# First attention: score products of two units together, then their four distance products

## The edit

From the third unit on, the step of an even unit issues the score products of that unit and of the next (four products), and then the distance products of both (four); the step of an odd unit issues neither. Units 0 and 1 stay as they were, and so does the memory attention. Filler, transposes and value products keep their steps, and the other engines' programs are not changed.

```diff
--- before.py
+++ after.py
@@ -753,23 +753,38 @@
             def attention(kind, fill=None, tail=None):
                 units, maps = score_items(kind)
                 a, nm, nt = PRE[kind], len(maps), len(TURNED[kind])
+                together = 2 if kind == "diff" else 1
+
+                def scores(u):
+
+                    h, i = units[u]
+                    for mi, m in enumerate(maps):
+                        t = u * nm + mi
+                        q, k, n = att_map(kind, h, i, m)
+                        if t >= 4:
+                            pe.wait_ge(S(a + "e"), t - 3)
+                        ins = mm(psum[:, t % 4, 0:n], q, k, True, kind == "mem")
+                        if kind == "mem":
+                            ins.then_inc(S("ms"), 1)
+
+                def distances(u):
+
+                    h, i = units[u]
+                    n = P * (i + 1)
+                    for t in (2 * u, 2 * u + 1):
+                        mm(psum[:, t % 4, 0:n], slopes[:, h, :], dist[:, 512 - n:512], False, True).then_inc(
+                            S("ds"), 1)
+
                 for u in range(len(units) + 3):
                     if u >= len(units) and tail is not None:
                         tail(u - len(units))
                     if u < len(units):
-                        h, i = units[u]
-                        for mi, m in enumerate(maps):
-                            t = u * nm + mi
-                            q, k, n = att_map(kind, h, i, m)
-                            if t >= 4:
-                                pe.wait_ge(S(a + "e"), t - 3)
-                            ins = mm(psum[:, t % 4, 0:n], q, k, True, kind == "mem")
-                            if kind == "mem":
-                                ins.then_inc(S("ms"), 1)
+                        batch = [u] if together == 1 or u < 2 else [u, u + 1] if u % 2 == 0 else []
+                        for x in batch:
+                            scores(x)
                         if kind == "diff":
-                            for t in (2 * u, 2 * u + 1):
-                                mm(psum[:, t % 4, 0:n], slopes[:, h, :], dist[:, 512 - n:512], False, True).then_inc(
-                                    S("ds"), 1)
+                            for x in batch:
+                                distances(x)
                         if fill is not None:
                             fill(u)
                     if 2 <= u < len(units) + 2:
```

## What the kernel has to compute

```python
def diff_attention(q, k, v, lam, slopes):
    ...
    def block(i):                       # 128 queries
        ...
        sc = jnp.einsum('bhcqd,bhckd->bhcqk', qb, k,
                        preferred_element_type=jnp.float32) * scale
        ...
        alibi = -slopes[:, None, None] * jnp.abs(dist)[None]
        sc = jnp.where((dist >= 0)[None, None, None], sc + alibi[None, :, None], -jnp.inf)
        p = jax.nn.softmax(sc, axis=-1)
        a = p[:, :, 0] - lam * p[:, :, 1]
        return jnp.einsum('bhqk,bhkd->bhqd', a.astype(v.dtype), v)
```

## The kernel as it stood

| | before |
|---|---|
| time, median of 3 runs | 1777.45 us (1776.7 to 1778.12) |
| span of the profiled execution | 1777.9 us |
| TensorE matmul busy | 1747.7 us, 98% |
| TensorE weight load busy | 1305.9 us, 73% |
| VectorE busy | 871.2 us, 49% |
| ScalarE busy | 583.0 us, 33% |
| GpSimd busy | 750.7 us, 42% |
| chain that ended last, by engine | PE 93%, DVE 5%, DMA 1%, ACT 1% |

### Its profile

The page is one execution under the profiler, slowest core; times in us unless marked ns, Lnnn a source line. Parts: engine busy times, 40 slices in busy tenths (PEclk is TensorE's granted clock), DMA queues, the critical chain, the costliest instruction groups (busy, mean ns, idle before and its releaser), DMA issues.

```text
span 1777.9 us, 22880 instructions
## 1 busy us (share of the span) xinstructions
PE 1747.7 (98%) x8545; PEld 1305.9 (73%) x8545; DVE 871.2 (49%) x1314; ACT 583.0 (33%) x1092; POOL 750.7 (42%) x623
## 2 busy tenths in 40 slices
PE   9999999999999999999999999999999999999999
PEld 6888877777787444443688877777788788888887
DVE  4221786666663244332551688887876532112211
ACT  2313445455233111111231345554462222212220
POOL 4454443434441000000341686777845454444452
PEclk9999999999999999999899999999999999999999
DMA  6323332225343899999731522222264233333321
GB/s 228 106 77 92 93 91 81 89 72 166 95 154 124 316 381 375 385 405 380 289 92 52 178 89 72 72 75 75 83 226 127 92 95 95 98 95 95 104 84 48
DMA packets 82935, 264.25 MB, mean 149 GB/s; under 512 B 9360, under 2 KB 10384, under 8 KB 82832
## 3 DMA queue, kind: packets, MB, share of 16 engines
q1 hardware_dynamic: 64608, 230.31, 38.5%
q10 hardware_dynamic: 15920, 28.32, 4.5%
q0 software_dynamic: 2304, 4.20, 0.6%
HBM read 249.16 MB, written 17.83 MB: 150 GB/s over the span
## 4 chain that ended last, share of the span: by engine, by line
PE 93%; DVE 5%; DMA 1%; ACT 1%; issue 0%; POOL 0%; ACTq 0%; DVEq 0%; SPq 0%; POOLq 0%
PE psum L654 89%; PE psum L1443 1%; PE psum L1058 1%; DVE area_r L2127 1%; DMA more<-stream 1%; DVE area L2184 1%; PE psum L786 1%; DVE area L2763 1%; DVE area_r L2126 0%; DVE area L2243 0%; DVE root L2168 0%; PE psum L1166 0%; ACT area L1612 0%; ACT root L1612 0%; DVE root L2333 0%
## 5 line engine op out<-in xcount | busy, mean ns | idle before, releaser
L654 PE MATMUL psum<-area_r,ring_hi 128*128 128x512 f32 x3104 | 974.4, 395 | 8.0 <-ACT root L1612 4.7
L529 POOL TENSOR_TENSOR ring_lo<-ring,ring_hi 128x512 fp32r<-128x512 f32 x420 | 568.3, 1376 | 775.6 <-ACT ring_hi L1612 770.6
L654 PEld LDWEIGHTS psum<-area_r,ring_hi 128*128 128x128 f32 x3104 | 577.5, 189 | 133.7 <-issue 17.2
L654 PE MATMUL psum<-area_r,ring_lo 128*128 128x512 f32 x1552 | 606.9, 391 | 0.0
L1612 ACT ACTIVATE ring_hi<-ring 128x1024 fp32r<-128x1024 f32 x210 | 221.5, 1058 | 551.9 <-PE psum L654 516.3
L654 PEld LDWEIGHTS psum<-area_r,ring_lo 128*128 128x128 f32 x1552 | 292.3, 188 | 62.7
L1612 ACT ACTIVATE area<-psum 128x512 f32<-128x512 f32 (+3 forms) x252 | 124.0, 518 | 209.8 <-PE psum L786 60.4
L654 PE MATMUL psum<-ring,area 128*64 128x512 f32 (+1 forms) x464 | 129.9, 600 | 2.3 <-issue 1.8
L654 PE MATMUL psum<-area 128*64 128x128 f32 (+8 forms) x880 | 115.6, 342 | 2.3 <-DVE area L2169 0.8
L2127 DVE TENSOR_TENSOR area_r<-area,area_r 128x512 fp32r<-128x512 f32 x82 | 99.3, 1211 | 2.8
L585 POOL DMA_INDIRECT area<-tokens,idx x16 | 16.1, 1009 | 195.8 <-DVE idx L2491 150.2
(11 more groups left out here) (248 smaller groups left out, 1586.2 us busy)
## 6 DMA issues: line engine op xcount, KB each, us to landing
ring<-stream SPq DMA_DIRECT2D x320, 512.0 KB, 3.7
more<-stream SPq DMA_DIRECT2D x48, 1024.0 KB, 8.3
gates<-root ACTq DMA_DIRECT2D x24, 256.0 KB, 2.0
area<-gates SPq DMA_DIRECT2D x24, 256.0 KB, 5.1
gates<-area ACTq DMA_DIRECT2D x20, 256.0 KB, 4.2
area<-gates ACTq DMA_DIRECT2D x20, 256.0 KB, 5.2
area<-xT SPq DMA_DIRECT2D x8, 256.0 KB, 4.2
area<-xT ACTq DMA_DIRECT2D x8, 256.0 KB, 3.2
```

What stands on the lines that cost most here:

```text
L529: ins = nc.gpsimd.tensor_tensor(ring_lo[:, c % RS, n], ring[:, c % R, n], ring_hi[:, c % RS, n].bitcast(F32), ALU.subtract)
L654: return nc.tensor.matmul(out, lhsT, rhs, start=first, stop=last)
```

## Forecast, written ahead of the run

TensorE was taken to bound the first attention: 15 pairs saving 0.40 us each, 6.0 us, less about 1.8 us of score-bank waits, left 4.2 us gained, so 1773.2 us, range 1770.4 to 1777.0.

## Measured

The kernel now needs 0.67% more time.

The changed kernel takes 1789.17 us (median of 4 runs, 1786.17 to 1791.38) against 1777.08 us before in the same comparison: a ratio of 1.0067, 95% interval 1.0055 to 1.0079, so it is 12 us slower.

The account below looks back on a forecast made before the run.

Parts of the forecast that it names:

- TensorE sets the pace: First attention: TensorE has work in every stretch from 262 to 370 us and is 93% of the chain of waits.
- unless the new order makes it wait: First attention: only TensorE's own order matters, its matrix work staying the same, with new waits as the one exception.
- a pair pays only once for going to 64 rows and back: Scores and distances, 15 pairs: about 0.45 us saved each, 6.8 us at most; taken as 0.40, or 6.0 us.
- the list of waits that the new order makes: Score banks: a pair's second unit needs the previous pair's banks one unit earlier, costing about 1.8 us in all.
- a wait of 0.2 us, seven times, and once at the start 0.4: TensorE's waits for score banks: exponentials end near 312.1 us, the bank is asked for near 312.0; about 1.8 us back.
- the 6.0 us less the priced waits: First attention: 6.0 us saved by pairing, less about 1.8 us of waits, leaves 4.2 us, which nothing later seems to swallow.
- The strongest way to the other side: Exponentials 1 us later in every pair, behind VectorE's delayed maxima: 15 waits of 0.8 us, 1782 us; slower by over 0.2%: 0.07.

## Looking back

### Why the prediction was wrong

The forecast was 4.2 us faster; the kernel became 12 us slower. The main cause is one wait that the forecast did not have: TensorE's filler (products of the gate projection between the attention's steps) waits for ScalarE to empty the filler's one PSUM bank, 13.5 us in 14 waits in the trace after, none before.

**Right: TensorE sets the pace, and it is a new wait that cost the time.** TensorE's matmul work fell from 1747.7 to 1744.2 us while the kernel grew. The forecast said "unless the new order makes it wait", and that is what it did.

**Right, in size: a pair pays only once for going to 64 rows and back.** The forecast took 0.40 us a pair, a little under the 0.45 that it read off one unit of 384 columns. The trace shows 0.45 us for a pair of 384 and 512 columns (scores 2.15 to 1.82 us, distances 1.04 to 0.92 us) and 0.37 us for one of 128 and 256. The overhead of a group of scores is 0.31 to 0.34 us before and after, whether two or four products stand in it. The Trainium skill, "TensorEngine Tiling (Array Packing)", section Key Properties, says that a change of tiling mode drains TensorE. The trace fits that, with about 0.33 us over the streaming time in each group, but no run here separates a drain from what else a group of scores may cost. For the 0.11 to 0.12 us at the distance products it is not shown that the rows are the reason: a filler right behind value products, with 128 rows on both sides, takes up to 0.1 us longer too.

**Wrong: the list of waits that the new order makes.** The forecast looked for late banks only where the change put its hands, at the score banks, and priced "a wait of 0.2 us, seven times, and once at the start 0.4"; the wait for the filler's bank it put at nothing, without a reason. But taking the scores out of the odd step also took away what stood between the value products of the even step and the filler of the odd one. While the odd unit's scores and distances ran (1.1 us for 256 columns, 1.8 for 512) ScalarE had copied the chunk out of the filler's bank. Its copy stands behind those of the transposed probabilities and of the output; with nothing in between TensorE waits 0.71 us in a pair without an output copy and 1.27 us in one with it. The rows before the change already held it: the forecast let 0.85 us of value products follow the transpose at 307.55 and then the filler at once, so from 308.40 on, while the two copies of the output and of the filler's bank end there at 309.72, 1.3 us later. Two runs show that this is the cause. With the copy of that bank moved ahead of the others on ScalarE, and the pairs kept, the kernel took 1775.4 us, 13.7 us less than the changed kernel. With no pairs at all, but the filler moved ahead of the odd unit's scores, it took 1794.1 us, with 13.5 us of the same wait in 14 places. The earlier copy without the pairs changed nothing (1777.6 us).

**Wrong: the size of the waits at the score banks.** In the steady heads a group of four scores takes the same 1.82 us over the value products that streaming and one overhead explain, so the second unit of a pair did not wait for the exponentials, not even with the filler's wait removed by the earlier copy. In that run the exponentials also end about 0.5 us sooner behind the transpose (3.9 us after it against 4.4 in the changed kernel), so whether the forecast's 0.2 us would show with ScalarE's old order and no wait for the filler's bank stays open. Only the first pair waited, longer than the 0.4 us that the forecast gave it: its scores took 2.58 us to the first distance product against 1.83 us later, 0.75 us, as the exponential that frees its last bank ended 1.4 us after the pair's first score began (266.61 and 265.22).

**Wrong: that the stage would keep nearly all it saves, the 6.0 us less the priced waits.** With the wait for the filler's bank gone, pairing gained 2.2 us, not 4.2, as the stage's length in the trace shows (147.51 against 149.67 us). The count by starts of the transposes: a head of four units takes 18.77 us instead of 19.35, so 0.58 is saved and not the 0.82 of its two pairs (0.45 and 0.37). The filler that follows four value passes still begins 0.18 us late, for the rest of the same bank wait. And the four fillers of a head take about 0.05 us longer together: the odd ones, now behind fp32 value products, up to 0.1 us longer (2.84 against 2.74 us), the even ones a little shorter. Six such heads give 3.5 us. The first head loses 1.0 us: 0.4 at its first pair, whose wait outweighs what it saves, and 0.8 at the filler behind it, less 0.2 from its second pair. The last head loses 0.3, as its value products now wait for the copy of an output (0.47 us in the list of waits).

For the changed kernel the same count is 20.99 us a head instead of 19.35, six times, or 9.8 us; 2.0 us more in the first head and 0.3 at the end: 12.1 us, the difference that was measured.

**The strongest way to the other side had the right shape and the wrong cause.** It named 15 waits of 0.8 us, one per pair, for exponentials that come late behind maxima and softmax on VectorE. There were 15 waits, 14 of them of 0.7 to 1.3 us before a filler, but for ScalarE's copies; that the count agrees is luck. (Its own terms, 15 times 0.8 less 6.0, would have made 1783.4 us, not the 1782 that it gave.)

### What to carry to other kernels

When work is taken out of a step, ask what it covered, not only what it needs elsewhere: list every semaphore that the next instructions in the step wait on and say what now stands between its release and its use. A filler that is summed in a single bank needs cover between its steps, as the copy that empties the bank may stand in line behind others; put that copy ahead of those needed later before the cover goes. The Trainium skill, "Perfetto Trace Analysis", section Matmuls, says that independent groups of products should rotate through PSUM banks, so that emptying one overlaps the next. With only one bank for the filler the trace shows the alternative, 0.71 to 1.27 us of standstill.

### What the runs showed that was not expected

Part of a wait on TensorE hides behind the modelled ends of its matmuls: the listed waits of a changed head are 1.98 us (0.71 and 1.27), while moving the copy shortened the head by 2.22 us (20.99 to 18.77). Starts show it: eight value passes are listed with 1.05 us, but where nothing waits the filler begins 0.83 us after them. And a copy that nobody waits for can be moved at no gain (1777.6 against 1777.8 us), and yet decide 13.7 us once another engine's order has changed.
